# A hybrid decoder layer on eight cores: the silu's product moved from GpSimd to VectorE, ten lower blocks in place of eight, and other costs in the planner of the engines' orders

**Profiler page.** How to read it: one execution, slowest core, us unless ns; L and a number is a source line. 1 busy time by engine, 2 the same in 40 slices (tenths; PEclk the granted TensorE clock), 3 DMA queues, 4 the chain that set the end, 5 groups by cost and what they waited for, 6 DMA issues and landing times. The chain is left out here.

```text
span 1204.5 us, 20642 instructions; the slowest of 8 cores (1180.5 to 1204.5 us)
## 1 busy us (share of the span) xinstructions
PE 1015.0 (84%) x7725; PEld 880.4 (73%) x7725; DVE 697.8 (58%) x1189; ACT 526.2 (44%) x1106; POOL 483.5 (40%) x630
## 2 busy tenths in 40 slices
PE   3689859986899777888279999999997389999996
PEld 2678758876788666654178778878785379999995
DVE  3646895668465894733143544454454347999732
ACT  5745434842385334443131322232233366666642
POOL 4759767755466670222023323232322012444200
PEclk9879978978899988677699999999998689999998
DMA  7445655674445334310672303020000743555551
GB/s 222 112 107 130 172 135 129 175 170 112 123 118 123 89 95 96 70 35 1 187 203 72 106 1 106 1 75 1 1 2 1 230 143 122 177 181 186 182 170 35
DMA packets 136898, 132.35 MB, mean 110 GB/s; under 512 B 38144, under 2 KB 120208, under 8 KB 136800
## 3 DMA queue, kind: packets, MB, share of 16 engines
q1 hardware_dynamic: 136800, 131.03, 38.5%
HBM read 99.65 MB, written 31.35 MB: 109 GB/s over the span
## 5 line engine op out<-in xcount | busy, mean ns | idle before, releaser
L1394 PE MATMUL g_ring<-g_u,g_kept 128*128 128x388 f32 (+7 forms) x816 | 142.2, 334 | 23.0 <-DVE g_kept L1201 15.9
L1394 PEld LDWEIGHTS g_ring<-g_u,g_kept 128*128 128x128 f32 (+1 forms) x816 | 125.3, 194 | 32.9 <-issue 20.3
L1829 POOL TENSOR_TENSOR s_a_row<-s_a_row,s_c_row 128x768 f32<-128x768 f32 (+5 forms) x53 | 73.6, 1388 | 185.8 <-DVE s_c_row L1934 185.8
L1394 PE MATMUL g_ring<-g_u,g_left 128*128 128x388 f32 (+2 forms) x720 | 129.7, 336 | 13.1 <-ACT g_stage L936 11.9
L1394 PEld LDWEIGHTS g_ring<-g_u,g_left 128*128 128x128 f32 x720 | 119.8, 197 | 16.4 <-ACT g_stage L936 13.1
L1154 DVE SCALAR_TENSOR_TENSOR g_out<-g_stage,g_conv_w,g_out 128x384 f32<-128x384 f32 (+2 forms) x144 | 108.8, 758 | 35.8 <-ACT g_stage L936 32.2
L2319 DVE TENSOR_TENSOR f_w_lo<-f_w_raw,f_w_hi 128x1024 fp32r<-128x1024 f32 (+1 forms) x76 | 96.5, 1270 | 47.0 <-ACT f_w_hi L2244 46.9
L2035 PE MATMUL s_acc<-s_w_hi,s_u 128*128 128x512 f32 x272 | 91.2, 405 | 22.8 <-DMA s_u<-u_d 19.4
L2380 PE MATMUL f_b_acc<-f_u_hi,f_w_hi 128*128 128x258 f32 x352 | 100.3, 285 | 0.0
L2380 PE MATMUL f_b_acc<-f_u_lo,f_w_hi 128*128 128x258 f32 x352 | 100.2, 285 | 0.0
L2380 PE MATMUL f_b_acc<-f_u_hi,f_w_lo 128*128 128x258 f32 x352 | 99.6, 283 | 0.0
(11 more groups left out here) (286 smaller groups left out, 2417.6 us busy)
## 6 DMA issues: line engine op xcount, KB each, us to landing
f_w_raw<-w_units SPq DMA_DIRECT2D x68, 512.0 KB, 3.9
u_d<-g_u SPq DMA_DIRECT2D x32, 512.0 KB, 5.3
s_u<-u_d SPq DMA_DIRECT2D x8, 1536.0 KB, 13.4
g_region<-proj SPq DMA_DIRECT2D x32, 256.0 KB, 4.3
g_x_in_t<-h SPq DMA_DIRECT2D x13, 512.0 KB, 5.4
proj<-g_out SPq DMA_DIRECT2D x32, 192.0 KB, 2.5
g_x_in_t<-w_in SPq DMA_DIRECT2D x12, 512.0 KB, 3.8
g_region<-w_in SPq DMA_DIRECT2D x8, 512.0 KB, 5.8
```

What stands on the lines that cost most here:

```text
L1394: last = nc.tensor.matmul(to, weights(tile, wt)[:, k, 0:m], u[:, p, b % 2, k, cols], start=(j == 0), stop=(j == len(parts) - 1))
L1829: nc.gpsimd.tensor_tensor(a_row[0:n, r, 0:heads, 0:w], a_row[0:n, r, 0:heads, 0:w], c_row[0:n, r, 0:heads, 1:w + 1], ALU.mult).then_inc(at ...
```

**Timings so far.**

| what | value |
| --- | --- |
| time, median of 3 runs | 1200.22 us (1197.07 to 1200.77) |
| the profiled execution's own time | 1206.99 us |
| its span on the slowest core (core 2) | 1204.5 us |
| spans of the 8 cores | 1180.5 to 1204.5 us |
| busy share of the span | PE 84%, DVE 58%, ACT 44%, POOL 40% |
| mean granted PE clock on core 2 | 0.905 |

**Reference program.**

```python
qkv = jax.nn.silu(causal_dwconv(jnp.concatenate([q, k, v], axis=-1), conv_w))
q = l2norm(q) * (GDN_DK ** -0.5);  k = l2norm(k)
beta = jax.nn.sigmoid(b);  g = -jnp.exp(A_log) * jax.nn.softplus(a + dt_bias)
A = jnp.where(strict, jnp.einsum("bhnid,bhnjd->bhnij", kb, kc) * decay, 0.0)   # per chunk of 64
T = lax.linalg.triangular_solve(eye + A, eye, left_side=True, lower=True, unit_diagonal=True)
def step(S, inp):                                                            # over the chunks
    v_new = u_n - w_n @ S
    o = qd_n @ S + qk_n @ v_new
    S = S * gl_n + kd_n.T @ v_new
o = rmsnorm(o, norm_w) * jax.nn.silu(z)
```

**Modification.**

1. The silu's product. POOL's two instructions (add 1, multiply) with their semaphore `raised_ok` go; DVE does `(stage + 1) * out` in one. SIL, SILQ and the z part of Q move from POOL's list to DVE's, with DVE ranks right ahead of U.
2. `ML`, the slots of `m_low`, goes from 8 to 10. The room comes from `half_ones`, a table of ones and zeros of two times 128 columns, which becomes two columns that the matmuls read broadcast.
3. The planner's costs: a column of the inverse from 0.36 + 0.0018 x to 0.40 + 0.0020 x; WS, F1, T1 and T4 a little dearer; SIL, SILQ and Q with DVE costs in place of POOL's. The lists of all engines are made anew from these.

```diff
-    KR, VR, ER, VS, ML, OS = 4, 2, 2, 4, 8, 3
+    KR, VR, ER, VS, ML, OS = 4, 2, 2, 4, 10, 3
...
-        COLS = [0.36 + 0.0018 * (COLUMNS - j) * (j + 1) for j in range(COLUMNS)]
+        COLS = [0.40 + 0.0020 * (COLUMNS - j) * (j + 1) for j in range(COLUMNS)]
...
-            "WS": [("ACT", 1.1), ("DVE", 1.2)], "X1": [("ACT", 1.3), ("POOL", 1.2)], "XS": [("ACT", 1.1), ("POOL", 2.5)],
+            "WS": [("ACT", 1.1), ("DVE", 1.3)], "X1": [("ACT", 1.3), ("POOL", 1.2)], "XS": [("ACT", 1.1), ("POOL", 2.5)],
-            "CV": [("DVE", 2.0)], "CVQ": [("DVE", 1.5)], "SIL": [("ACT", 0.6), ("POOL", 2.3)], "SO": [("SP", 0.5), ("DMA", 1.2), ("LAG", 2.0)],
-            "SILQ": [("ACT", 0.5), ("POOL", 1.7)], "ST": [("SP", 0.5), ("DMA", 0.8), ("LAG", 2.0)],
+            "CV": [("DVE", 2.0)], "CVQ": [("DVE", 1.5)], "SIL": [("ACT", 0.6), ("DVE", 0.75)], "SO": [("SP", 0.5), ("DMA", 1.2), ("LAG", 2.0)],
+            "SILQ": [("ACT", 0.5), ("DVE", 0.6)], "ST": [("SP", 0.5), ("DMA", 0.8), ("LAG", 2.0)],
...
-            "F1": [("PE", 1.4), ("ACT", 0.5), ("DVE", 1.4), ("POOL", 3.2)], "MS": [("SP", 2.0), ("DMA", 0.5), ("LAG", 2.0)],
+            "F1": [("PE", 1.4), ("ACT", 0.5), ("DVE", 1.4), ("POOL", 3.6)], "MS": [("SP", 2.0), ("DMA", 0.5), ("LAG", 2.0)],
-            "T1": [("PE", 0.6), ("ACT", 1.3)], "T2": [("PE", 0.45), ("ACT", 0.7)], "T3": [("PE", 0.45), ("ACT", 0.7)],
-            "T4": [("PE", 0.6), ("ACT", 2.5)], "T5": [("PE", 1.1), ("ACT", 0.8)], "TO": [("DVE", 0.4)],
+            "T1": [("PE", 0.6), ("ACT", 1.5)], "T2": [("PE", 0.45), ("ACT", 0.7)], "T3": [("PE", 0.45), ("ACT", 0.7)],
+            "T4": [("PE", 0.6), ("ACT", 2.9)], "T5": [("PE", 1.1), ("ACT", 0.8)], "TO": [("DVE", 0.4)],
...
-            "DVE": "KS SP V TO A1 A2 A3 F1 D QN2 FO OT H X2 U CV CVQ WS",
+            "DVE": "KS SP V TO A1 A2 A3 F1 D QN2 FO OT H X2 SIL SILQ P U CV CVQ WS",
...
-                after = TAKES[kind] + ([("POOL", 2.0)] if kind == "Q" and SHORT_TILES[what[1]][0] == "z" else [])
+                after = TAKES[kind] + ([("DVE", 0.6)] if kind == "Q" and SHORT_TILES[what[1]][0] == "z" else [])
...
-        half_ones = m_.sb("half_ones", [P, 2, P])
+        half_ones = m_.sb("half_ones", [P, 2])
...
-            def swish(to, from_, n):
-                pool.wait_ge(tanh_ok, n + 1)
-                nc.gpsimd.tensor_scalar(from_, from_, 1.0, None, ALU.add).then_inc(raised_ok, 1)
-                pool.wait_ge(raised_ok, n + 1)
-                nc.gpsimd.tensor_tensor(to, from_, to, ALU.mult).then_inc(silu_ok, 1)
...
+            def swish(to, from_, n):
+                dve.wait_ge(tanh_ok, n + 1)
+                nc.vector.scalar_tensor_tensor(out=to, in0=from_, scalar=1.0, in1=to, op0=ALU.add, op1=ALU.mult)\
+                  .then_inc(silu_ok, 1)
...
-                    for m, left in enumerate((half_cum[:], half_ones[:, 0], half_ones[:, 1])):
+                    for m, left in enumerate((half_cum[:], half_ones[:, 0:1].to_broadcast([P, P]), half_ones[:, 1:2].to_broadcast([P, P]))):
...
-        "half_ones": np.stack([np.repeat(row // 64 == n, P, 1) for n in range(2)], axis=1).astype(np.float32),
+        "half_ones": np.stack([row[:, 0] // 64 == n for n in range(2)], axis=1).astype(np.float32),
```

More of the change, by code:

```diff
@@ L519, in project_and_delta @@
         ring_free = m_.sems("ring_free", RING)
-        tap_ok, taps_in, taps_ok, conv_ok, tanh_ok, raised_ok, silu_ok, convq_ok, qs_stored = (
-            m_.sem(n) for n in "tap_ok taps_in taps_ok conv_ok tanh_ok raised_ok silu_ok convq_ok qs_stored".split())
+        tap_ok, taps_in, taps_ok, conv_ok, tanh_ok, silu_ok, convq_ok, qs_stored = (
+            m_.sem(n) for n in "tap_ok taps_in taps_ok conv_ok tanh_ok silu_ok convq_ok qs_stored".split())
         ab_ps, ain_ok, aneg_ok, aexp_ok, one_ok, ln_ok, soft_ok, g_ok, beta_ok, rate_ok = (
@@ L784, in triangle @@
                 nc.gpsimd.tensor_tensor(g_tri[:, n % 2], heads(half_tri), at(c, g, H), ALU.mult).then_inc(gtri_ok, 1)
-            def swish(to, from_, n):
-                pool.wait_ge(tanh_ok, n + 1)
-                nc.gpsimd.tensor_scalar(from_, from_, 1.0, None, ALU.add).then_inc(raised_ok, 1)
-                pool.wait_ge(raised_ok, n + 1)
-                nc.gpsimd.tensor_tensor(to, from_, to, ALU.mult).then_inc(silu_ok, 1)
             for ev in ORDER["POOL"]:
                 kind, a = ev[0], ev[1:]
[L795 to L805, removed]
+                if kind == "X1":
                     t, = a
@@ L1155, in convolve @@
                                                    in1=to, op0=ALU.mult, op1=ALU.add).then_inc(tap_ok if k < TAPS else sem, 1)
+            def swish(to, from_, n):
+                dve.wait_ge(tanh_ok, n + 1)
+                nc.vector.scalar_tensor_tensor(out=to, in0=from_, scalar=1.0, in1=to, op0=ALU.add, op1=ALU.mult)\
+                  .then_inc(silu_ok, 1)
             for ev in ORDER["DVE"]:
                 kind, a = ev[0], ev[1:]
-                if kind == "X2":
+                if kind == "SIL":
+                    n, w = conv_at[a], width(a[0])
+                    swish(out[:, n % OS, 0:w], stage[:, n % 2, 0:w], n)
+                elif kind == "SILQ":
+                    n, = a
+                    swish(q[:, SHORT_TILES[n][1]], stage[:, n % 2, 0:QW], len(CONVS) + n)
+                elif kind == "Q":
+                    n = a[0]
+                    dve.wait_ge(evac_ok, NBK * NL + n + 1)
+                    swish(z[:, SHORT_TILES[n][1]], stage[:, n % 2, 0:QW], len(CONVS) + n)
+                elif kind == "X2":
                     t, h = a
@@ L1558, in _ @@
                         for p in halves:
-                            last = nc.tensor.matmul(bank("FO", c, 1)[:, p * GH * H:(p + 1) * GH * H], half_ones[:, p],
+                            last = nc.tensor.matmul(bank("FO", c, 1)[:, p * GH * H:(p + 1) * GH * H], half_ones[:, p:p + 1].to_broadcast([P, P]),
                                                     g_tri[:, slot].rearrange("p h k -> p (h k)"), start=True, stop=True)
```

**After the run.** The kernel now needs 2.9% less time.

The changed kernel takes 1164.44 us at the median of four runs (1161.65 to 1168.44). The kernel before, timed beside it, has 1200.49 us. The ratio is 0.9711, with a 95% interval of 0.9667 to 0.9756: 2.9% faster. Ratios here leave out the executions in which one die ran at a lower clock, while some medians still hold them, so a ratio need not be the quotient of two medians.

What follows compares the result with a forecast made beforehand. It took the joined stage, with last write at 573.15 us, as what counts, no engine full throughout. Terms -10 + 4 - 11 = -17 us gave 1190 us for the profiled execution, 1183 us for the median, range 1172 to 1192.

Steps and rivals of the forecast that it cites:

- Which stretch decides: Joined stage, ending at 573 us: F1(11) to F1(13) decide batch 2's start at 404.24; later stages only shift.
- Term one: Silu's product ready sooner on VectorE: 70% of ScalarE's 14.1 us of waits return, -10 us (bounds 0 and -14).
- Term two: VectorE's 56 added instructions lengthen two batches of inverses by 7.8 us, half offset by fewer stalls: +4 us (0 to +8).
- The stalls by the rule: Two-input VectorE and SBUF-reading GpSimd operations exclude each other; the new instruction stays exposed: Term two at +8, forecast 4 us later.
- Term three: Ten slots and new planner costs let F1(11) run ahead of projection shares on TensorE: -11 us (0 to -27).
- The ones table: Broadcast column read by matmuls of L1454 and L1559: 0, or +2 us if each took twice as long.
- A: Rival: VectorE waits for the tanh, so batches and recurrence stand too: +11 us, 1211 us; with other slower ones 0.22.
- B: Rival: order stays, slots and costs move nothing, earlier start eaten in the batches: -2 us, 1198 us; chance 0.12.
- C: Rival: F1 goes ahead in full on TensorE, -12 + 4 - 27 = -35 us: 1165 us; with beyond, chance 0.16.
- hint on the clock: In C: a fuller TensorE may get a better clock, 0.97 where full against 0.76 in 253 to 303 us.

Runs made afterwards that it cites:

- e6: The changed kernel with the planner's old costs of columns, WS, F1, T1 and T4: ratio 0.9628 to the kernel before.
- e11: The changed kernel with the old costs and tile 13 moved from batch 2 to batch 3 of the inverses: 1153.19 us, ratio 0.9587.
- e1: The kernel before, its lists kept, with only the silu's 56 products moved from GpSimd to VectorE: 1186.16 us, ratio 0.9856.
- e5: e1 plus two idle GpSimd instructions per product, behind the tanh, on a tile nobody reads: 1208.35 us, ratio 1.0043 to the kernel before.
- e12: e1 with GpSimd still waiting in its list for each of the 56 tanh results, without arithmetic: ratio 0.9883 to the kernel before.
- e2: The changed kernel's lists, slots and costs, but the silu's product put back on GpSimd in two instructions: 1183.94 us, ratio 0.9857.
- e4: The kernel before with ten slots and the ones table as a broadcast column, lists unchanged: 1205.99 us, ratio 1.0025.
- e7: The kernel before with the new planner costs alone, eight slots and the product on GpSimd: ratio 0.9995.

**Why the prediction was right in direction and short in size.**

**Which stretch decides** held in part. Batch 2's start moved with F1(11) to F1(13), as forecast. But it is not the end of the stage: from e6 to e11 it moves by 16.9 us and the last z by 5.0. And the stages behind did not only shift, they took some 7 us more (623.2 and 630.0 us from the last z to the end of the span); why is open.

**Term one, latency, -10 us, and the sentence under it: "POOL is no bound, so its some 120 us less are worth nothing by themselves".** The sentence is the step that failed: it put GpSimd's freed time at nothing, and it was worth some 20 us (22 by e1 against e5, 19 by e12 against e5). With it given back as idle work, e1's 17 us vanish (1.0043); with waits alone they stay (e12). The latency row was read rightly, ScalarE did wait 14.1 us, but I took 70% of it to come back. With the lists held 5.0 us did (9.1 in e1). The fall to 5.6 in after is in part the new order's, as e2, with the product still on GpSimd, has 7.8.

**Term two, VectorE's extra work, +4 us.** The 56 instructions take 0.53 us each and not 0.6 to 0.8. I charged 7.8 us for them in the batches and credited half for lifted stalls. With the lists held, e1 against e4, batch 1 takes 48.6 and not 49.4 us and batch 2 43.3 and not 44.5: 2 us less, not 4 more. With GpSimd's work kept (e5) they take 49.9 and 47.0. The changed kernel's batches are longer, 58.9 and not 49.7, and 48.7 and not 44.5 us. The second looks like my "2 to 4 us longer", but that is chance: e2, with the product on GpSimd, has 62.7 and 51.0, so the new order makes them longer. Together terms one and two stood at -6 us against e1's -17.

**The stalls by the rule.** VectorE's multiply-adds of two SBUF inputs ran at 801 ns with GpSimd's product there and at 693 without. The Trainium skill (SBUF — State Buffer, "SBUF: two separate sides") says that such a VectorE operation and a GpSimd operation that reads SBUF shut each other out. The trace agrees for GpSimd's instructions with two inputs, in the 0.41 us above; beside its one-input addition, which reads SBUF too, no multiply-add was held beyond 759 ns. I used the rule against the change, since its new VectorE instruction is exposed too. Its larger effect here was for it, as L791 no longer holds VectorE up.

**Term three, slots and costs, -11 us.** Measured by e2: -17 us. The place was right, F1(11) came 4 us after its keys' landing (294.99 issued, 5.9 us at the median to landing, 305.07 run). The size was taken from the projection shares between landing and F1(11) alone. The gap shrank by 37.8 us to 63.3, not by 11 to about 90: the keys went out ahead of the inverses, and F1(13) followed F1(11) by 29.5 us and not by 35. But half of such a gain is paid elsewhere. For the order by itself, e2 against e4: the gap is 35.7 us shorter, copy 1 6.8 us later, batch 2 6.5 us longer and step 19 4.7 us later behind its copy, together 35.7 - 6.8 - 6.5 - 4.7 = 17.7 us, and step 19 is indeed at 448.7 and not 466.4. I forecast neither the large gain nor what it is paid with. And I named the slots and the new costs as what puts the order right. Each alone moves nothing (e4, e7), and the pairs above show that the product's new place in the plan does it, which the term does not hold.

**The ones table, 0.** Held as far as it was measured: 281 ns for 20 instructions before and after, and e4 within its interval.

**The rivals.** A fell: 4.7 us of waits for the tanh. B fell: the order moved. C had the time, 35 us, but not for its reason; by its sum the F1 term would be -27, and e2 has -17. What it lacked is what terms one and two were short of. Its hint on the clock has a row, from 253 to 303 us of the kernel after, against the earlier trace rows: 

```profile
253.00:303.00 50.00, 42.69 (x225) 40.42 (x224) 43.77 (x89) 20.55 (x44) 10.35 (x10) 0.90 0.69 162
```

TensorE is busy 42.69 us of 50 and not 32.81, and was granted 0.90 and not 0.76 of its clock. How much of the time this gives back was not measured.

**What to carry to other kernels.**

An engine that is 40% busy and on no critical chain can still be costly, since its work can lengthen a neighbour's: before pricing a move at "latency only", compare the mean and the shortest time of the same instruction on the other engine, and look at what ran beside the long ones. To find out what such a move brought, put the work back as idle work, and then only its waits. When a planner makes the order, any changed cost, slot or engine is a draw of a new order: measure the order by itself, with the arithmetic held fixed.

**What the runs showed of the hardware.**

56 more VectorE instructions of 0.53 us raised its busy time by 5 us where 112 GpSimd instructions left, and by 27 us (697.8 to 725.2) where GpSimd kept as many. The page of e5:

```profile
PE 1015.8 (84%) x7725; PEld 881.3 (73%) x7725; DVE 725.2 (60%) x1245; ACT 526.3 (44%) x1106; POOL 479.7 (40%) x631
```

One fused VectorE instruction took 565 ns on the wide tile, in the place of two on GpSimd, 1105 ns for the product and 1261 ns for the addition ahead of it. A wide multiply-add on VectorE that met a TENSOR_TENSOR of GpSimd and was held by it ended 0.41 us after it, and one beside an idle GpSimd took at most 619 ns. And a GpSimd engine that only waits, 56 times, in its list cost nothing clear of noise (e12 against e1).
